# Router on raw mixed rows, with the norm and modulation folded into its matrix and bias, and normed rows made by ScalarE and GpSimd

## The chip, the cores and the metric

One core of a Trainium2 chip. The metric is the device time of one execution in microseconds. The engines are PE (TensorE), DVE (VectorE), ACT (ScalarE), POOL (GpSimd) and SP (SyncE, which here only issues transfers). Each runs its own list of instructions in order, and semaphores join them.

## The reference, cut to what matters

A sequence of 512 tokens of width 1024 passes a mixer (attention and a state-space model side by side) and then a mixture of 32 experts, of which each token takes four. The change lies between the two:

```python
x = x + g1 * mix                                          # x1 in the kernel
h2 = rms_norm(x, norm2_w) * (1.0 + sc2) + sh2             # rms over the 1024 columns
logits = h2 @ router_w + router_b                         # 32 experts
top_vals, top_idx = lax.top_k(logits, 4)
gates = softmax(top_vals)
# rows of h2, sorted by expert, padded to blocks, go through the expert's MLP;
# x = x + g2 * (sum over the four of gate * expert output)
```

## The kernel before

The tokens are four tiles `t` of 128 rows. All arithmetic is float32, and each float32 matmul shows as two matmul instructions in the trace.

*Mixer's end.* PE multiplies the concatenated outputs with `w_out` in two halves for each tile (`mix_part`): the attention half early, the state-space half in `mix(0)` to `mix(3)` (L1889), 8 matmuls each. Between them lie the GLU matmuls (L1876), ahead of which PE waits until `norm_router_loaded` says that `glu_w`, `norm2_w`, `router_w` (`rw`) and `router_b` (`rb`) have landed, and the sums of squares for the state-space norm (L1886, a 128x128 weight and one column each). DVE's `mix_rows(t)` (L1414) scales, gates and adds: then `x1[:, t]` is ready.

*Norm and router.* For each tile ACT squares and sums `x1` and takes the root (`x1_root`, which also stores the `x1` rows for the program's end). DVE's `norm_rows` (L1425) makes `h2`: the reciprocal, a pass with `(1 + sc2) * norm2_w` (in `mod[:, 2]`), a pass adding `sh2` (in `mod[:, 1]`). `h2` has room for two tiles, so tile `t` waits until tile `t - 2` is stored and turned. ACT's `h2_out` issues the store of the rows to `h2_rows` in HBM and copies PE's transposes (`h2_turn`, L1894) to `h2T`; PE's `router` multiplies with `rw` in four column groups, ACT's `logit_parts` copies the partial sums, and PE's `logits` adds the groups up. DVE's `choose(t)` (L1434) adds `rb`, takes the four best and writes one-hots (`oh4`) and `mask`.

*Ordering.* With the counts of the first two tiles DVE's `order_positions` (L1373) ranks the experts; PE's matmuls L1940 to L1950 count and turn for it. `eat` (L1456) tells SP which expert comes next, which releases chunk 12 of the weights (L542). After `choose(3)` come the slots of rows in blocks, POOL's gather of `h2` rows by index (L781), and the loop over blocks of 32 rows.

*Experts.* Their weights, 384 MB, stream through 24 slots of 1 MB on SP's queue. The first 12 chunks are loaded during the mixer's end; later ones wait for `eat`, for the gather, and then for slots that become free (`w_used`).

Each engine's order around the change is written out by hand. DVE's and PE's lists before:

```python
mix_rows(0); mix_rows(1); norm_rows(0); mix_rows(2); norm_rows(1); mix_rows(3)       # DVE
norm_rows(2); choose(0); norm_rows(3); choose(1); choose(2); order_positions(); choose(3)
mix(0); mix(1); mix(2); h2_turn(0); mix(3); router(0); h2_turn(1); logits(0)         # PE
router(1); h2_turn(2); logits(1); router(2); h2_turn(3); logits(2)
# counts of tiles 0 and 1, router(3), the ordering's matmuls, logits(3)
```

Of the kernel before, what the change touches and what calls it, by code (L numbers as in the profile page):

```python
# [32 lines left out]
P = 128  # L33
# [111 lines left out]
def program(nc, I, out):  # L145
# [8 lines left out]
    with ctx:  # L154
# [132 lines left out]
        warm = pack("table_warm", [P, 2], kept=1)  # L287

# [58 lines left out]
        def w_half(slot, i):  # L347
# [16 lines left out]
          mixer_w_loaded mixer_s_loaded norm_router_loaded xr_loaded  mix_mm x1_ready x1_stored h2_ready h2_stored0 h2_stored1 h2_tr h2_ev  # L364
          rp_mm lgT_ready r_mm lg_ready g_exp route_in rank_mm part_mm blocks_ready consts2 bias_src bias_ready sel_ready
          oh_ready idx_mm idx_ready idx_next idx_out xs_loaded idx_sum scat_ready xs_tr x_ev
          w_used g_min g_sg lin_step act_ready act_tr act_ev y2_ev y2_stored
          fin_rows0 fin_rows1 fin_rows2 fin_done fin_stored""".split()
# [3 lines left out]
        fin_loaded = [(s["fin_rows0"], 16), (s["fin_rows1"], 0), (s["fin_rows2"], 0)] + [  # L372
# [26 lines left out]
        def _(sp):  # L399
# [110 lines left out]
            sp.dma_start(rb[:], I["router_b"][0].partition_broadcast(P)).then_inc(s["norm_router_loaded"], 16)  # L510
            def chunk(n, e=None):
# [73 lines left out]
        def _(pool):  # L585
# [184 lines left out]

            pool.wait_ge(s["x1_ready"], NT)
# [37 lines left out]
        def _(act):  # L809
# [226 lines left out]
            def logit_parts(t):  # L1036

                act.wait_ge(s["rp_mm"], t + 1)
                if t:
                    act.wait_ge(s["r_mm"], t)  # L1040
# [40 lines left out]
        def _(dve):  # L1081
# [316 lines left out]
            dve.wait_ge(s["norm_router_loaded"], 64)  # L1398
            dve.wait_ge(s["mod_loaded"], 32 + 64)
            ch(dve.scalar_tensor_tensor(mod[:, 2], mod[:, 2], 1.0, n2w[:], ALU.add, ALU.mult))  # L1400
# [44 lines left out]
            norm_rows(0)  # L1445
            mix_rows(2)
            norm_rows(1)
# [149 lines left out]
        def _(pe):  # L1597
# [275 lines left out]
            pe.wait_ge(s["norm_router_loaded"], 64)  # L1873
# [20 lines left out]
            def h2_turn(t):  # L1894
                pe.wait_ge(s["h2_ready"], t + 1)
# [5 lines left out]
                for k in range(KT):  # L1901
                    last = tr(bank[4 + k // 4][:, (k % 4) * P:(k % 4) * P + P], h2[:, t % 2, k * P:(k + 1) * P], ident[:])
                last.then_inc(s["h2_tr"], 1)

            def router(t):
                pe.wait_ge(s["h2_ev"], 2 * (t + 1))
                if t:
                    pe.wait_ge(s["lgT_ready"], t)
                for k in range(KT):
# [10 lines left out]
            pe.wait_ge(s["mixer_s_loaded"], 16)  # L1920
            pe.wait_ge(s["s5_done"], 4)
# [4 lines left out]
            h2_turn(0)  # L1926
# [180 lines left out]
```

## Time and profile before

| | |
|---|---|
| time, median of three runs | 1538.32 us (1536.62 to 1540.86) |
| the profiled execution | 1532.81 us, of which the span on the page is 1531.1 us |
| PE busy | 90% of the span |
| DVE, ACT, POOL busy | 34%, 20%, 29% |
| DMA | 493 MB, 322 GB/s over the span |

Durations here are from the one profiled execution. Times in a row are from the start of its span, in microseconds unless marked ns. Shares of busy time are averages over stages: the mixer takes about the first 435 us, the routing some 30 us, the experts the rest.

### The profile page before, as it was taken

The page shows a single profiled execution, that of the slowest core. Times are in us where ns is not written, and L with a number is a line of the kernel's source. Part 1 is how long each engine was busy: PE and PEld are TensorE (multiplying, and loading weights), DVE is VectorE, ACT ScalarE, POOL GpSimd, SP SyncE. Part 2 cuts the span into 40 slices and gives each one's busy share as a digit, 9 for nine tenths or more (in the row PEclk, how much of TensorE's full clock was granted, in tenths as well). Part 3 has the DMA queues.
Part 4 walks back from the last instruction along what each step waited for, and adds up shares of the span by engine and source line. Part 5 has one row for each costly group of instructions (what it writes and reads, how often), then busy time and mean ns, then how long its engine had stood idle before and what let it go on. Part 6 is the DMA issues. An engine that isn't in the chain of part 4 may idle for free.

```text
span 1531.1 us, 45583 instructions
## 1 busy us (share of the span) xinstructions
PE 1381.9 (90%) x18649; PEld 776.6 (51%) x18649; DVE 526.9 (34%) x1333; ACT 302.2 (20%) x840; POOL 450.4 (29%) x653
## 2 busy tenths in 40 slices
PE   2899999999969999999999889698999989899990
PEld 1446555456445545555555445254545545455550
DVE  3798546763384212222222112121212112122225
ACT  4223256562221101111111011010101111111110
POOL 4056998906501211221121112021111111121120
PEclk9899999999978999999999999699999999999995
DMA  9642145756467799999999999999999999999977
GB/s 251 231 55 56 55 97 166 236 171 196 177 260 299 319 391 377 377 415 415 412 415 395 417 416 374 415 415 415 388 414 394 415 417 415 416 414 416 415 295 275
DMA packets 108753, 493.45 MB, mean 322 GB/s; under 512 B 18032, under 2 KB 22432, under 8 KB 72064
## 3 DMA queue, kind: packets, MB, share of 16 engines
q1 hardware_dynamic: 98336, 468.55, 79.2%
q0 software_dynamic: 8416, 16.98, 3.0%
q10 hardware_dynamic: 1888, 6.30, 1.2%
q8 instruction: 86, 1.41, 0.4%
q14 instruction: 27, 0.22, 0.0%
HBM read 474.18 MB, written 17.84 MB: 321 GB/s over the span
## 4 chain that ended last, share of the span: by engine, by line
PE 60%; DMA 20%; DVE 8%; SPq 7%; ACT 3%; issue 1%; ACTq 0%; DVEq 0%; POOLq 0%
PE bank L2020 25%; PE bank L2002 14%; DMA w_split<-mlp_w 10%; DMA w_ring<-mlp_w 6%; SPq L521 5%; PE bank L1847 4%; PE bank L1678 4%; SPq L524 3%; PE bank L1773 2%; PE bank L2038 2%; PE bank L1995 2%; DMA x_all<-x 1%; DVE in_ops L1085 1%; DMA ada_half<-ada_w 1%; PE bank L1782 1%
## 5 line engine op out<-in xcount | busy, mean ns | idle before, releaser
L2020 PE MATMUL bank<-w_ring,xs_T 128*32 128x256 f32 x10240 | 595.8, 387 | 10.7 <-DMA w_ring<-mlp_w 10.5
L2020 PEld LDWEIGHTS bank<-w_ring,xs_T 128*32 128x32 f32 x10240 | 331.2, 112 | 237.0 <-DMA w_ring<-mlp_w 17.5
L2002 PE MATMUL bank<-w_ring,act_T 128*32 128x256 f32 x4416 | 279.5, 388 | 25.6 <-DMA w_ring<-mlp_w 25.6
L1551 DVE TENSOR_SCALAR glu<-bank 128x128 f32<-128x128 f32 x160 | 46.7, 292 | 461.3 <-PE bank L2020 461.3
L2002 PEld LDWEIGHTS bank<-w_ring,act_T 128*32 128x32 f32 x4416 | 127.5, 110 | 117.6 <-issue 21.6
L1060 ACT ACTIVATE bank<-glu 128x128 f32<-128x128 f32 x160 | 44.5, 278 | 719.3 <-DVE glu L1551 719.3
L803 POOL DMA_INDIRECT ys_rows<-y_rows_sb,row_idx x80 | 82.6, 1032 | 304.8 <-DVE y_rows_sb L1085 300.2
L795 POOL COPY row_idx<-row_table 128x1 int32 x80 | 16.4, 205 | 461.6 <-PE bank L1989 448.8
L1085 DVE TENSOR_TENSOR y_rows_sb<-bank,gate_quarters 128x256 f32<-128x256 f32 x80 | 34.0, 425 | 341.7 <-PE bank L2002 341.7
L781 POOL DMA_INDIRECT xs<-h_rows,row_idx x82 | 85.8, 1046 | 85.9 <-POOL row_idx L795 53.0
L1678 PE MATMUL bank<-dense_ring,h_T 128*128 128x512 f32 x192 | 83.3, 593 | 0.7 <-ACT kpad L900 0.7
L1064 ACT ACTIVATE act_T<-bank 128x128 f32<-128x128 f32 x160 | 44.4, 278 | 185.1 <-PE bank L2038 185.1
L1995 PE MATMUL bank<-b_cat,expert_sel 96*32 96x256 bf16 x960 | 72.4, 285 | 0.7 <-ACT xs_T L1056 0.6
L1773 PE MATMUL bank<-qk_T,q_masked 128*128 128x512 f32 x128 | 64.6, 628 | 1.7 <-ACT q_masked L956 1.7
L2002 PE MATMUL bank<-w_split,act_T 128*32 128x256 f32 x704 | 49.7, 403 | 13.2 <-DMA w_split<-mlp_w 13.2
L1678 PEld LDWEIGHTS bank<-dense_ring,h_T 128*128 128x128 f32 x192 | 36.2, 190 | 44.9 <-issue 44.0
L1308 DVE TENSOR_REDUCE att_small<-bank 128x1 f32<-128x512 f32 x64 | 41.2, 686 | 49.3 <-PE bank L1773 49.0
L2038 PEld LDWEIGHTS bank<-ident,lin 128*128 128x128 f32 x160 | 22.3, 140 | 66.2 <-DVE lin L1085 64.5
L2038 PE MATMUL bank<-ident,lin 128*128 128x128 f32 x160 | 52.8, 330 | 0.1
L1555 DVE SCALAR_TENSOR_TENSOR lin<-lin,glu 128x128 f32<-128x128 f32 x160 | 46.8, 292 | 5.7
L1085 DVE TENSOR_TENSOR lin<-lin,bank 128x128 f32<-128x128 f32 x160 | 45.9, 287 | 5.6 <-ACT bank L1060 0.2
L1552 DVE TENSOR_SCALAR lin<-bank 128x128 f32<-128x128 f32 x160 | 45.0, 281 | 0.0
(389 smaller groups left out, 1393.9 us busy)
## 6 DMA issues: line engine op xcount, KB each, us to landing
w_ring<-mlp_w SPq DMA_DIRECT2D x368, 1024.0 KB, 20.8
ada_half<-ada_w SPq DMA_DIRECT2D x16, 1024.0 KB, 5.3
w_split<-mlp_w SPq DMA_DIRECT2D x32, 512.0 KB, 20.0
dense_ring<-w_in SPq DMA_DIRECT2D x4, 2048.0 KB, 9.8
dense_ring<-ada_w SPq DMA_DIRECT2D x3, 2048.0 KB, 30.4
final_rows<-ys_rows SPq DMA_DIRECT2D x4, 1024.0 KB, 13.2
final_rows<-ys_rows SPq DMA_DIRECT2D x2, 2048.0 KB, 14.7
ada_slab<-ada_w SPq DMA_DIRECT2D x1, 2048.0 KB, 39.8
```

The costliest lines, as they stand in the source:

```text
L521: sp.dma_start(wring[slot][:], src).then_inc(w_loaded[slot], 16)
L781: pool.indirect_dma_start(out=xs[:], out_offset=None, in_=h2_v, in_offset=bass.IndirectOffsetOnAxis(ap=numbers, axis=0), bounds_check=last ...
L803: pool.indirect_dma_start(out=ys_v, in_=ysb[:], in_offset=None, out_offset=bass.IndirectOffsetOnAxis(ap=idx[:, 3:4], axis=0), bounds_check ...
L1085: return dve.tensor_tensor(o, a, b_, op)
L1555: dve.scalar_tensor_tensor(l, l, 1.0, g, ALU.add, ALU.mult).then_inc(s["lin_step"], 1)
L1678: last = mm(bk[:], hT[:, k, t * P:(t + 1) * P], ring[:, slot, k, :], start=(k == 0), stop=(k == KT - 1))
L1773: mm(score_bank(n, c)[:], qm[:, t % 2, g % 4, g // 4, :], qkT[:, 1, g // 4, :], start=True, stop=True).then_inc(s["sc_mm"], 1)
L1847: last = mm(bank[(0 if part else 4) + 2 * (t % 2) + k][:], cat_s[:, c, t * P:(t + 1) * P] if part else cat_a[t][:, c, :], wout[part][:, c, ...
L1995: mm(bk[BLK * j:BLK * j + BLK, 0:ZW], selE[:, e:e + 1].to_broadcast([96, BLK]), bcat[:, first + ZW * j:first + ZW * j + ZW], start=True, s ...
L2002: last = mm(bk[BLK * j:BLK * j + BLK, 0:ZW], x(h0 + i), w_half(SLOT[n], i)[:, ZW * j:ZW * j + ZW], start=False, stop=(stop and i == 1))
L2020: last = mm(bank[q][BLK * j:BLK * j + BLK, 0:ZW], x_part(k), w_half(SLOT[n], q)[:, ZW * j:ZW * j + ZW], start=False, stop=(k == KT - 1))
L2038: last = tr(bank[4 + q][:, h * P:(h + 1) * P], lin[:, q, h * P:(h + 1) * P], ident[:])
```

## The change

The router's product no longer waits for the normed rows. With `r` the reciprocal root of a row, `h2 @ rw + rb` equals `r * (x1 @ (w * rw)) + (sh2 @ rw + rb)`, where `w = (1 + sc2) * norm2_w` belongs to the rows of `rw`. So:

- SP loads `sh2`, `sc2` and `norm2_w` a second time as columns (`mcol`, 128 partitions by 24 words, word by word), on the same semaphore, which PE and DVE now await at 96.
- PE multiplies the `sh2` columns, broadcast to a 128x128 weight, with the unscaled `rw` into bank 7, ahead of `mix(0)` (8 matmuls of 32 columns). DVE waits for it, adds it to `rb`, scales `rw` by `w`, and tells PE (`rw_ready`).
- PE turns `x1` in place of `h2`. `choose` multiplies by the row's `r` and adds `rb`.
- ACT makes `h2 = r * x1` (`h2_scale`), POOL multiplies by `mod[:, 2]` and adds `mod[:, 1]`, and SP stores the rows; ACT issued that store before. `h2_scale(2)` and `h2_scale(3)` wait for the stores of tiles 0 and 1.
- `order_positions` stands after `choose(1)` and ahead of `choose(2)`; the lists of DVE and ACT change by it.

Three old semaphores make room for the three new ones; two loads at the program's end signal on semaphores of its beginning.

```diff
@@ SP
+            sp.dma_start(mcol[:, 0:2], dram["mod_rows"][0, D:3 * D].rearrange("(a k p) -> p a k", a=2, p=P)).then_inc(s["norm_router_loaded"], 16)
+            sp.dma_start(mcol[:, 2], I["norm2_w"][0].rearrange("(k p) -> p k", p=P)).then_inc(s["norm_router_loaded"], 16)
...
             for n in range(10, 12):
                 chunk(n)
+            for t in range(NT):
+                sp.wait_ge(s["h2_ready"], t + 1)
+                sp.dma_start(dram["h2_rows"][t * P:(t + 1) * P, :], h2[:, t % 2, :]).then_inc(s[f"h2_stored{t % 2}"], 16)
             sp.wait_ge(s["mix_mm"], 2 * NT)
@@ POOL
+            for t in range(NT):
+                pool.wait_ge(s["h2_scaled"], t + 1)
+                ch(pool.tensor_tensor(h2[:, t % 2], h2[:, t % 2], mod[:, 2], ALU.mult))
+                pool.tensor_tensor(h2[:, t % 2], h2[:, t % 2], mod[:, 1], ALU.add).then_inc(s["h2_ready"], 1)
             pool.wait_ge(s["x1_ready"], NT)
             ch(pool.memset(xs[:], 0.0))
@@ ACT
-            def h2_out(t):
-                act.wait_ge(s["h2_ready"], t + 1)
-                act.dma_start(dram["h2_rows"][t * P:(t + 1) * P, :], h2[:, t % 2, :]).then_inc(s[f"h2_stored{t % 2}"], 16)
+            def h2_scale(t):
+                act.wait_ge(s["r_ready"], t + 1)
+                if t >= 2:
+                    act.wait_ge(s[f"h2_stored{t % 2}"], 16 * (t // 2))
+                act.activation(h2[:, t % 2], x1[:, t], ACT.Identity, scale=sq_s[:, 5 * t + 4:5 * t + 5]).then_inc(s["h2_scaled"], 1)
+
+            def turn_out(t):
                 act.wait_ge(s["h2_tr"], t + 1)
...
             x1_root(0)
             x1_root(1)
-            h2_out(0)
+            turn_out(0)
             x1_root(2)
             logit_parts(0)
-            h2_out(1)
+            h2_scale(0)
+            turn_out(1)
+            logit_parts(1)
+            h2_scale(1)
             x1_root(3)
-            logit_parts(1)
-            for t in range(2, NT):
-                h2_out(t)
-                logit_parts(t)
+            h2_scale(2)
+            turn_out(2)
+            h2_scale(3)
+            logit_parts(2)
+            turn_out(3)
+            logit_parts(3)
@@ DVE
+            ch(dve.scalar_tensor_tensor(mcol[:, 3], mcol[:, 1], 1.0, mcol[:, 2], ALU.add, ALU.mult))
+            dve.wait_ge(s["r_mm"], 1)
+            ch.free(tt(rb[:], rb[:], bank[7][:, 0:E], ALU.add))
+            ch(tt(rw[:], rw[:], bc(mcol[:, 3], 2, E, [P, KT, E]), ALU.mult))
+            dve.nop().then_inc(s["rw_ready"], 1)
             ch(dve.scalar_tensor_tensor(mod[:, 2], mod[:, 2], 1.0, n2w[:], ALU.add, ALU.mult))
...
-            def norm_rows(t):
+            def root_rows(t):
                 dve.wait_ge(s["m_rt"], t + 1)
-                ch(dve.reciprocal(SQ(t, 4), SQ(t, 3)))
-                if t >= 2:
-                    dve.wait_ge(s[f"h2_stored{t % 2}"], 16 * (t // 2))
-                    dve.wait_ge(s["h2_tr"], t - 1)
-                ch(dve.scalar_tensor_tensor(h2[:, t % 2], x1[:, t], SQ(t, 4), mod[:, 2], ALU.mult, ALU.mult))
-                tt(h2[:, t % 2], h2[:, t % 2], mod[:, 1], ALU.add).then_inc(s["h2_ready"], 1)
+                dve.reciprocal(SQ(t, 4), SQ(t, 3)).then_inc(s["r_ready"], 1)
 
             def choose(t):
-                dve.wait_ge(s["r_mm"], t + 1)
-                tt(lg[:], bank[7][:, 0:E], rb[:], ALU.add).then_inc(s["lg_ready"], 1)
+                dve.wait_ge(s["r_mm"], t + 2)
+                dve.wait_ge(s["r_ready"], t + 1)
+                dve.scalar_tensor_tensor(lg[:], bank[7][:, 0:E], SQ(t, 4), rb[:], ALU.mult, ALU.add).then_inc(s["lg_ready"], 1)
...
             mix_rows(3)
-            norm_rows(2)
+            root_rows(2)
             choose(0)
-            norm_rows(3)
             choose(1)
+            root_rows(3)
+            order_positions()
             choose(2)
-            order_positions()
             dve.wait_ge(s["part_mm"], 3)
             dve.tensor_copy(eat[:], bank[1][:, 0:E]).then_inc(s["blocks_ready"], 1)
             choose(3)
@@ PE
             pe.wait_ge(s["mixer_s_loaded"], 16)
+            pe.wait_ge(s["norm_router_loaded"], 96)
+            pe.wait_ge(s["xp_read"], 2 * NT)
+            for k in range(KT):
+                last = mm(bank[7][:, 0:E], mcol[:, 0, k:k + 1].to_broadcast([P, P]), rw[:, k, :], start=(k == 0), stop=(k == KT - 1))
+            last.then_inc(s["r_mm"], 1)
             pe.wait_ge(s["s5_done"], 4)
...
-                    last = tr(bank[4 + k // 4][:, (k % 4) * P:(k % 4) * P + P], h2[:, t % 2, k * P:(k + 1) * P], ident[:])
+                    last = tr(bank[4 + k // 4][:, (k % 4) * P:(k % 4) * P + P], x1[:, t, k * P:(k + 1) * P], ident[:])
```

## Rows read from the trace of the kernel before

**Rows 1.** The page: transfer rate in 40 slices, and the chain's shares

```profile
GB/s 251 231 55 56 55 97 166 236 171 196 177 260 299 319 391 377 377 415 415 412 415 395 417 416 374 415 415 415 388 414 394 415 417 415 416 414 416 415 295 275
...
PE 60%; DMA 20%; DVE 8%; SPq 7%; ACT 3%; issue 1%; ACTq 0%; DVEq 0%; POOLq 0%
```

**Rows 2.** Waits of SP's queue from 340 to 560: total us, times, longest

```profile
SPq L542 <- DVE expert_at L1456: 39.1, 1, 39.1
```

**Rows 3.** Chain of waits, whole span: start, us, what; within the expert stage

```profile
786.15 19.04 DMA w_split<-mlp_w
```

**Rows 4.** Chain of waits, from the GLU matmuls to the last choice

```profile
379.37 13.73 PE bank L1876 x32
...
399.97 3.88 PE bank L1886 x32
403.85 23.67 PE bank L1847 x48
...
428.39 6.88 PE bank L1847 x16
...
438.08 1.30 DVE h_tile L1431
...
447.17 0.20 DVE logits L1085
...
450.62 0.23 DVE visit_rows L1385
...
452.25 0.20 DVE logits L1085
...
453.54 0.38 DVE mask L1442
```

**Rows 5.** Timeline of PE: start, us, line, operation, output and inputs, idle before

```profile
440.68 1.97 PE L1902 MATMUL bank<-ident,h_tile 128*128 128x128 f32 x8 [2.00 <-DVE h_tile L1085]
442.44 0.47 PE L1918 MATMUL bank<-row_of,logit_parts 128*128 128x32 f32 x2
443.82 1.08 PE L1911 MATMUL bank<-h_T,router_w 128*32 128x128 f32 x16 [0.91 <-ACT h_T L1033]
```

**Rows 6.** Windows: length, busy by engine, granted clock, DMA share, GB/s

```profile
403.00:403.40 0.40, 0.40 (x3) 0.40 (x3) 0.40 (x1) 0.00 (x0) 0.40 (x4) 0.50 0.00 0
...
409.50:410.00 0.50, 0.50 (x2) 0.19 (x1) 0.00 (x0) 0.00 (x0) 0.00 (x0) 0.82 1.01 426
...
420.60:435.00 14.40, 14.40 (x41) 6.61 (x39) 10.44 (x12) 3.97 (x8) 0.00 (x0) 1.00 1.01 410
```

**Rows 7.** Tile dcol: its loads (ns, first and last start) and time to landing

```profile
L611 POOL DMA_DIRECT2D dcol<-s_d x8: 628/628/669, 8.9 to 13.3; - x8
...
DMA to landing us min/median/max: 15.8/17.3/19.1
```

**Rows 8.** Timeline of ACT behind the last mixer matmuls

```profile
435.90 0.28 ACT L1041 ACTIVATE logit_parts<-bank 128x128 f32<-128x128 f32 x1 [3.79 <-PE bank L1911]
...
436.90 1.09 ACT L1033 ACTIVATE h_T<-bank 128x512 f32<-128x512 f32 x2 [0.71 <-PE bank L1902]
...
438.37 1.06 ACT L1024 ACTIVATE x_squares_out<-x_tile 128x1024 f32<-128x1024 f32 x1 [0.39 <-DVE x_tile L1085]
```

**Rows 9.** Lines L626 and L628 on POOL: ns min/median/max, starts, shapes

```profile
L626 POOL TENSOR_TENSOR out_ops<-cp,powers x10: 1056/1058/1390, 94.3 to 126.1; 128x512 f32<-128x512 f32 x10
...
L628 POOL TENSOR_TENSOR out_ops<-out_ops,tmp_pool x5: 2354/2377/2864, 98.9 to 128.3; 128x1024 f32<-128x1024 f32 x5
```

**Rows 10.** Line L1030, the four stores of h2 rows: time to landing

```profile
DMA to landing us min/median/max: 2.6/2.6/7.7
```

**Rows 11.** Tile o_norm on DVE: one PSUM input, then two inputs in SBUF

```profile
L1278 DVE TENSOR_TENSOR o_norm<-bank,sum_recip x4: 680/686/692, 251.8 to 344.8; 128x512 f32<-128x512 f32 x4
L1085 DVE TENSOR_TENSOR o_norm<-o_norm x4: 681/731/1801, 254.8 to 345.5; 128x512 f32<-128x512 f32 x4
```

**Rows 12.** Timeline of POOL: the first gather

```profile
457.94 1.15 POOL L781 DMA_INDIRECT xs<-h_rows,row_idx  x1 [19.59 <-POOLq L780]
```

More of the change, by code:

```diff
@@ L287, in program @@
         warm = pack("table_warm", [P, 2], kept=1)
+        mcol = pack("mod_columns", [P, 4, KT])
         oh4 = at("onehot4", 148, [P, NT, TOPK, E])
@@ L363, in program @@
           y_mm y_sq y_cube y_sig y_done y_tr y_ev g_mm g_sig s_act s_sq s5_done
-          mixer_w_loaded mixer_s_loaded norm_router_loaded xr_loaded  mix_mm x1_ready x1_stored h2_ready h2_stored0 h2_stored1 h2_tr h2_ev
+          mixer_w_loaded mixer_s_loaded norm_router_loaded xr_loaded  mix_mm x1_ready x1_stored rw_ready r_ready h2_scaled h2_ready h2_stored0 h2_stored1 h2_tr h2_ev
           rp_mm lgT_ready r_mm lg_ready g_exp route_in rank_mm part_mm blocks_ready consts2 bias_src bias_ready sel_ready
-          oh_ready idx_mm idx_ready idx_next idx_out xs_loaded idx_sum scat_ready xs_tr x_ev
+          oh_ready idx_mm idx_ready idx_out xs_loaded idx_sum scat_ready xs_tr x_ev
           w_used g_min g_sg lin_step act_ready act_tr act_ev y2_ev y2_stored
-          fin_rows0 fin_rows1 fin_rows2 fin_done fin_stored""".split()
+          fin_rows0 fin_done fin_stored""".split()
         s = {n: sem(n) for n in names}
@@ L371, in program @@
         w_loaded = [sem(f"w_loaded{c}") for c in range(SLOTS)]
-        fin_loaded = [(s["fin_rows0"], 16), (s["fin_rows1"], 0), (s["fin_rows2"], 0)] + [
+        fin_loaded = [(s["fin_rows0"], 16), (s["slab_loaded"], 16), (s["c_loaded"], 16)] + [
             (ring_sem[0], 48), (ring_sem[1], 160), (ring_sem[2], 160)]
@@ L1039, in logit_parts @@
                 if t:
-                    act.wait_ge(s["r_mm"], t)
+                    act.wait_ge(s["r_mm"], t + 1)
                 act.activation(lgT[:], bank[6][:, 0:P], ACT.Identity).then_inc(s["lgT_ready"], 1)
@@ L1396, in list_experts @@
                 ch.sync()
-            dve.wait_ge(s["norm_router_loaded"], 64)
+            dve.wait_ge(s["norm_router_loaded"], 96)
             dve.wait_ge(s["mod_loaded"], 32 + 64)
+            ch(dve.scalar_tensor_tensor(mcol[:, 3], mcol[:, 1], 1.0, mcol[:, 2], ALU.add, ALU.mult))
[3 more added lines that the diff above has]
+            dve.nop().then_inc(s["rw_ready"], 1)
             ch(dve.scalar_tensor_tensor(mod[:, 2], mod[:, 2], 1.0, n2w[:], ALU.add, ALU.mult))
@@ L1444, in _ @@
             mix_rows(1)
-            norm_rows(0)
+            root_rows(0)
             mix_rows(2)
-            norm_rows(1)
+            root_rows(1)
             mix_rows(3)
-            norm_rows(2)
+            root_rows(2)
             choose(0)
-            norm_rows(3)
             choose(1)
+            root_rows(3)
+            order_positions()
             choose(2)
-            order_positions()
             dve.wait_ge(s["part_mm"], 3)
@@ L1892, in mix, with x1_turn @@
                 mix_part(t, 1)
-            def h2_turn(t):
-                pe.wait_ge(s["h2_ready"], t + 1)
+            def x1_turn(t):
+                pe.wait_ge(s["x1_ready"], t + 1)
                 if t == 0:
@@ L1908, in router @@
                     pe.wait_ge(s["lgT_ready"], t)
+                else:
+                    pe.wait_ge(s["rw_ready"], 1)
                 for k in range(KT):
@@ L1920, in _ @@
             pe.wait_ge(s["mixer_s_loaded"], 16)
+            pe.wait_ge(s["norm_router_loaded"], 96)
+            pe.wait_ge(s["xp_read"], 2 * NT)
+            for k in range(KT):
+                last = mm(bank[7][:, 0:E], mcol[:, 0, k:k + 1].to_broadcast([P, P]), rw[:, k, :], start=(k == 0), stop=(k == KT - 1))
+            last.then_inc(s["r_mm"], 1)
             pe.wait_ge(s["s5_done"], 4)
@@ L1925, in _ @@
             mix(2)
-            h2_turn(0)
+            x1_turn(0)
             mix(3)
             router(0)
-            h2_turn(1)
+            x1_turn(1)
             logits(0)
             router(1)
-            h2_turn(2)
+            x1_turn(2)
             logits(1)
             router(2)
-            h2_turn(3)
+            x1_turn(3)
             logits(2)
@@ L1944, in _ @@
             router(3)
-            pe.wait_ge(s["route_in"], 4)
+            pe.wait_ge(s["route_in"], 3)
             for i in range(PMAX):
@@ L1948, in _ @@
             last.then_inc(s["part_mm"], 1)
-            pe.wait_ge(s["route_in"], 5)
+            pe.wait_ge(s["route_in"], 4)
             mm(bank[1][:, 0:E], eB[:], ordm[:], start=True, stop=True).then_inc(s["part_mm"], 1)
```

1 line of the change is left out of this document (removed).

## The prediction

> **What bounds the kernel now.** I read the page first. The chain that ended last is PE and DMA by turns, and from the routing on the core moves some 415 GB/s nearly to the end [rows 1]: the expert weights, 32 times 12 MB, set the pace there. The queue view then shows what starts that stream: SP stands 39.1 us in front of chunk 12 of the weights until DVE has written `eat`, the last third of the routing [rows 2]; the later chunks hang on the gather behind it. A wait for weights deep in the stream (19 us at 786) ends with a transfer, not with work of an engine [rows 3]. So whatever moves the end of the routing moves the stream and the end of the program by as much; nothing behind it has slack that a later start could use, as every load there is released by the routing or by blocks that follow it. The question is when `choose(3)`, the last choice of experts, ends, and for that I followed the chain of waits from the GLU matmuls to there [rows 4].
>
> In that stretch PE alone is on the path from 379.37 to 435.27 but for short steps: GLU, the sums of squares (399.97), three mixer groups in one row (403.85), the fourth (428.39). I call 435.27, the end of the fourth, E. From E on the path is mostly DVE: `mix_rows(3)`, `norm_rows(2)` (two passes like that of 1.30 at 438.08, some 2.5), the choices, the ordering of experts, and `choose(3)`, which ends at 453.92 = E + 18.65.
>
> **The bias pass of PE (adds, ahead of E).** Eight matmuls with a 128x128 weight and 32 columns stand in PE's order behind the sums of squares and ahead of `mix(0)`, where PE has no idle time: all of it is on the path. Each call shows as two instructions. The nearest rows: a logits pair took 0.47 at 1.2 GHz [rows 5], so 8 x 0.47 = 3.8; the sums of squares, also one 128x128 weight for each matmul, took 3.88 for 32, which gives 1.9 for 16 at 2.4 GHz. The granted clock decides. It stood at 0.50 of full by 403.0, while PE ran the one-column matmuls without a gap, and rose again only at about 409.6, after 5.8 us of wide mixer matmuls [rows 6]. The pass starts at 403.85, so it runs at 1.2 GHz: 3.8. If the clock still rose at 409.6, `mix(0)`, which would start at 407.7, would spend 1.9 us at the low level where it spends 5.8 now; at half speed that gives back half of 3.9, and the net would be 1.9. The row I take it to be nearest to is the stretch of narrow matmuls during which the clock fell: such work does not bring it back. So 3.8, bounds 1.9 and 3.9 (a row of 8 transposes, also one 128x128 weight each, took 1.97 at the low level [rows 5]; twice that is 3.9).
>
> **DVE ahead of E.** It now waits for the bias pass, then adds it to `rb`, scales `rw` (256 elements), and only then does the old constants (one pass over 1024 columns, as 438.08 in [rows 4], and small ones). Queued behind that wait are `sel_ready`, on which GpSimd's tables wait, and `mix_rows(0)`. But `mix_rows(0)` waits for PE's `mix(0)`, 6.9 us of matmuls behind the bias pass, and `rw` is first read at E. Cost nothing; without that cover, the length of these steps, some 2.5 us by that row (an estimate).
>
> **The two loads by SP.** `mcol` is 3072 single words, issued behind `rb` at about 360.2. PE waits for them ahead of the GLU matmuls (379.4), which is on the path. The nearest row is `dcol`: eight loads of 512 words, issued from 8.9 to 13.3, landing up to 19.1 us after issue [rows 7], so 4096 words within 23.5 us while other loads ran; 3072 at that pace take 18 us and land at 378. I take nothing; the upper bound is 360.2 + 23.5 - 379.4 = 4.3.
>
> **Behind E: what DVE gives and what ScalarE and GpSimd get.** DVE loses two passes over 1024 columns for each tile (2.5 us, four times). `root_rows` keeps the reciprocal, `choose` folds the scale into the add. In their place, for each tile: an ACT pass from `x1` (a square of that shape took 1.06 [rows 8]), two GpSimd passes, and a store that SP issues once GpSimd is done. The new waits matter more than the work. `h2` has two halves, so ACT's `h2_scale(2)` waits until tile 0 is stored and `h2_scale(3)` until tile 1 is. Behind `h2_scale(3)` in ACT's order stands `logit_parts(2)`; PE's `logits(2)` waits for that; behind `logits(2)` in PE's order stand the matmuls that count the chosen; and `order_positions` on DVE waits for these. So GpSimd's pace gets into the routing.
>
> GpSimd's price: its multiply of 512 columns took 1.058, an add of 1024 took 2.377 [rows 9]. A tile is 2 x 1.06 + 2.38 = 4.5 us, bounds 4.2 (both passes as the multiply) and 5.7 (the longest of each). A store of 512 KB landed 2.6 us after issue, 7.7 when it met the weight prefetch [rows 10]; that prefetch had the DMA engines full until 435 (share 1.01 [rows 6]), and by then it has ended. I take 2.6.
>
> From E, in us: ACT's `logit_parts(0)` at 0.63 (435.90 now [rows 8]) takes 0.28, `h2_scale(0)` 1.06: 2.0. GpSimd tile 0 until 6.5, tile 1 until 11.0 (ACT delivered it at 5.2, after the copy of the transposes, 1.09, `logit_parts(1)` and a wait for PE). The store lands at 13.7. `h2_scale(3)` 14.8, `logit_parts(2)` 15.1, logits 0.47, the counting matmuls 0.3 (an estimate from the logits pair): 15.9. `order_positions`: from 447.17 to 450.85 one choice and the ordering take 3.68, a choice alone 1.67 (452.25 to 453.92), so 2.0, plus two small DVE steps of 0.2: 18.3. `choose(2)`, now behind it, 20.0; `eat` 0.2; `choose(3)` 21.8. Against 18.65 that is **+3.2**.
>
> **DVE beside GpSimd.** Tile 2 keeps GpSimd busy until 15.5 and tile 3 until 20.0, so the ordering and `choose(2)` run wholly beside tile 3. DVE steps with two inputs in SBUF took 0.69 to 0.73 as a rule and up to 1.80 during GpSimd's scan, one with an input in PSUM at most 0.69 [rows 11]: the extra is about one GpSimd pass. Three such steps lie on the path (the rank lookup, the visit one-hot, the one-hot of `choose(2)`) against two passes of 2.1 and 2.4. From 0 to 4.5; I take half, **+2.2**.
>
> The Trainium skill, SBUF — State Buffer, section Who interferes with whom, states more: with two SBUF inputs on DVE and a GpSimd instruction that reads SBUF, the second to issue is blocked until the first is through. By it the upper end would hold; the 1.80 row agrees with one whole pass, the medians don't show how often it is met.
>
> **Sum.** 3.8 + 3.2 + 2.2 = 9.2. The profiled execution took 1532.81 (span 1531.1): 1542.0 on its terms. It was 5.5 below the median of the runs shown, 1538.32, which the result is compared with: **1547.5**. GpSimd ends tile 3 at E + 20 and its store at 22.7; the first gather, at 457.94 or E + 22.7 now [rows 12], moves to about 28, so the move of the store to SP is hidden, with 5 us to spare. SP's four new waits stand ahead of chunk 12, which `eat` releases at 20.2 anyway.
>
> **Rivals.** *The port in full*: DVE's ordering is held through both passes of tile 3. For it: the 1.80; against: the medians. 3.8 + 3.2 + 4.5 = 11.5: 1549.8. It is the case that the rule of the Trainium skill above gives.
> *Not slower, the stores never hold ACT.* Place: `h2_scale(2)`, which ACT could reach at about E + 7.0 (`h2_scale(1)` ends at 5.2; the issue, square and root of tile 3 are some 1.8). It decides there: if tile 0 is stored by then, with two passes in 2.4 us, 1.2 each, the scale (1.06), the copy (1.09), PE's router and turn at the low clock (1.08 and 1.97 [rows 5]), logits and counts (0.8) end at 13.0, and `choose(3)` at 18.9, +0.3, with GpSimd out of DVE's way early. With the bias at 1.9 to 3.8: 1540.5 to 1542.4, within what a measurement can tell. Against: GpSimd's rows are twice that long.
> *The relief carries*: DVE was the bound, ACT's passes fit into its idle time, and two normings of 2.5 come back whole: -5.1, with the bias at 1.9: 1535.1, still within the bound; if PE's wait behind E covers the bias as well, 1533.2, just faster. For it: DVE is the engine of the path behind E. Against: ACT does the new pass ahead of the copy that PE waits for.
> *The words land late*: +4.3 more, 1551.8.
>
> **How the numbers follow.** Forecast 0.52, port 0.18, stores never hold 0.13, relief 0.10, late words 0.05, other 0.02. A measurement of this kernel can tell about 0.3% (4.6 us) from no change. Forecast, port and late words are slower: 0.75, with a little of the rest 0.76. Within: 0.18. Faster: 0.06, half of the relief. The range takes in the third case and the bounds of the sum: low 1541, high 1553 (3.9 + 3.2 + 4.5 and 1.2 us more for each of two tiles are 14.0, 1552.3).
>
> **What would show it.** Right: a row of 16 narrow matmuls of about 3.8 ahead of the mixer; ACT's third 1024-column scale starting some 2.6 us after GpSimd's second pass ends, not when ACT is free; the counting matmuls about E + 16; `choose(3)` at E + 22 to 26. Wrong: GpSimd passes near 1 us, no idle time of ACT ahead of the scales, a clock that is up when `mix(0)` starts, or a stream that starts later and still ends at the old time.

## The result and the profile after

The changed kernel took 1552.82 us (median of five runs, 1548.36 to 1553.81) against 1538.32 for the kernel before: slower by a ratio on record of 1.0105, 95% interval 1.0063 to 1.0147 (the two medians divided give 1.0094). The direction was forecast; 1547.5 was 5.3 us short.

The profiled execution took 1553.81 us (span 1552.0), 21.0 more than that of before. Cut at the two marks of the prediction, E (the end of the last mixer matmul) and the end of `choose(3)`, and at the first GLU matmul, the two profiles are:

| stretch | before | after | difference | forecast |
|---|---|---|---|---|
| start to first GLU matmul | 379.2 | 392.0 | +12.7 | 0 |
| GLU to E | 56.05 | 57.8 | +1.7 | +3.8 |
| E to end of `choose(3)` | 18.65 | 26.7 | +8.05 | +5.4 |
| `choose(3)` to end of span | 1077.2 | 1075.6 | -1.6 | 0 |

Over the two stretches that the change touches, 9.8 us were lost where 9.2 were forecast, but not where: 2.1 less ahead of E and 2.65 more behind it. The 12.7 lie ahead of anything that was changed.

The chain of waits of after, from E on (start, us, what), against [rows 4]:

```profile
449.73 0.62 PE bank L1933 x16
450.37 0.28 ACT logit_parts L1055
450.65 1.04 ACT h_tile L1042
...
451.77 2.90 POOL h_tile L779
454.74 2.48 POOL h_tile L780
457.22 2.31 POOL h_tile L779
459.60 2.35 POOL h_tile L780
461.97 2.67 DMA h_rows<-h_tile
...
465.78 0.27 ACT logit_parts L1055
466.09 0.63 PE bank L1940 x2
466.72 0.17 PE bank L1967 x2
466.96 0.15 DVE rank_cols L1395
...
467.24 1.79 DVE rank_cmp L1397
...
469.38 2.32 DVE rank_onehot L1400
...
476.05 0.38 DVE mask L1462
```

Before, DVE and PE took turns here. Now four GpSimd passes and a store stand in the chain, and behind them two steps on 32x32 elements that take 1.79 and 2.32 us. DVE's timeline of before has the same two at 0.23:

```profile
449.01 0.23 DVE L1378 TENSOR_SCALAR rank_cmp<-rank_keys,rank_cols 32x32 f32<-32x32 f32 x1
...
449.60 0.23 DVE L1381 TENSOR_SCALAR rank_onehot<-iota_e,rank_cols 32x32 f32<-32x32 f32 x1
```

The timelines of ACT (the two scalings that wait for a store) and of POOL (the two passes over tile 3, then its idle time until the gather) show both in detail; the bracket is the idle time ahead and what ended it:

```profile
459.95 1.15 ACT L1042 ACTIVATE h_tile<-x_tile,sq_small 128x1024 f32<-128x1024 f32 x1 [3.85 <-DMA h_rows<-h_tile]
...
464.73 1.15 ACT L1042 ACTIVATE h_tile<-x_tile,sq_small 128x1024 f32<-128x1024 f32 x1 [2.65 <-DMA h_rows<-h_tile]
...
466.64 2.35 POOL L779 TENSOR_TENSOR h_tile<-h_tile,modulation 128x1024 f32<-128x1024 f32 x1
469.07 2.34 POOL L780 TENSOR_TENSOR h_tile<-h_tile,modulation 128x1024 f32<-128x1024 f32 x1
...
480.45 1.15 POOL L791 DMA_INDIRECT xs<-h_rows,row_idx  x1 [8.79 <-POOLq L790]
```

`rank_cmp` ends at 469.03 and GpSimd's pass at 468.99; `rank_onehot` ends at 471.70 and the next pass at 471.41. DVE waits for a pass to end, twice.

PE's timeline ahead of E shows the bias pass (L1946), right behind the sums of squares (L1906):

```profile
412.55 3.72 PE L1906 MATMUL bank<-ones,sq_T 128*128 128x1 f32 x32
416.13 3.60 PE L1946 MATMUL bank<-router_w,mod_columns 128*128 128x32 f32 x16
419.54 13.01 PE L1867 MATMUL bank<-w_out,cat_s 128*128 128x512 f32 x26
```

The 12.7 us show in PE's timeline 250 us earlier, at the matmuls that prepare the scan's chunks (64 columns each). Before first, then after:

```profile
125.74 7.33 PE L1695 MATMUL bank<-u_chunks,in_ops 128*128 128x64 f32 x64 [1.38 <-ACT in_ops L872]
132.90 0.61 PE L1685 MATMUL bank<-ident,qk_stage 128*128 128x128 f32 x4
133.35 7.26 PE L1695 MATMUL bank<-u_chunks,in_ops 128*128 128x64 f32 x64
```

```profile
126.61 11.51 PE L1715 MATMUL bank<-u_chunks,in_ops 128*128 128x64 f32 x64 [1.38 <-ACT in_ops L882]
137.91 1.06 PE L1705 MATMUL bank<-ident,qk_stage 128*128 128x128 f32 x4
138.77 13.75 PE L1715 MATMUL bank<-u_chunks,in_ops 128*128 128x64 f32 x64
```

The same matmuls behind the same 1.38 us of idle time. In the windows from 120 to 160 us (length, busy by engine, granted clock, DMA share, GB/s), before and after, the granted clock is 1.00 and 0.66 on average: after spent part of this window at the level of 1.2 GHz, before stayed at 2.4.

```profile
120.00:160.00 40.00, 37.45 (x207) 26.23 (x206) 33.83 (x48) 12.21 (x24) 28.41 (x33) 1.00 0.23 53
```

```profile
120.00:160.00 40.00, 38.07 (x186) 33.24 (x184) 23.42 (x30) 11.22 (x21) 16.99 (x25) 0.66 0.23 53
```

### The profile page after: what moved, and what is told of

Same layout as the page of the kernel before. It is cut to its first block, busy times and chain, and to the rows that moved or that the text cites. A ratio compares the mean times of both kernels' runs of the same rounds, so it can differ in the third digit from the quotient of the medians.

```text
span 1552.0 us, 45632 instructions
## 1 busy us (share of the span) xinstructions
PE 1390.2 (90%) x18665; PEld 790.7 (51%) x18665; DVE 525.6 (34%) x1328; ACT 306.3 (20%) x844; POOL 465.8 (30%) x661
## 4 chain that ended last, share of the span: by engine, by line
PE 64%; DMA 18%; SPq 8%; DVE 4%; ACT 3%; issue 1%; POOL 1%; ACTq 0%; DVEq 0%; POOLq 0%
PE bank L2047 25%; PE bank L2029 14%; DMA w_split<-mlp_w 11%; PE bank L1698 5%; SPq L524 5%; PE bank L1867 4%; DMA w_ring<-mlp_w 3%; SPq L527 3%; PE bank L1793 2%; PE bank L1690 2%; PE bank L2065 2%; PE bank L2022 2%; PE bank L1715 2%; DMA x_all<-x 1%; DMA ada_half<-ada_w 1%
```

## The experiments

**Is the early fall of the clock the change's doing?** Both kernels again, and both with a filler: three dummy matmuls of 256 columns into the idle time ahead of the chunk inputs.

```diff
+            pe.wait_ge(s["q_ev"], 1)
+            for i in range(3):
+                mm(bank[0][:, 0:256], ident[:], hT[:, i, 0:256], start=True, stop=True)
             pe.wait_ge(s["u_loaded"], 16 + 16 * STEPS)
```

> The kernel before, unchanged. Of the 21.0 us between the two profiled executions, 12.7 lie ahead of the GLU matmuls, where both run the same work: PE's chunk-input matmuls (64 columns) took 11.5 and 13.6 us in the changed kernel, at the low clock, and 7.3 and 7.1 before. Theory A, chance: whether the clock falls at that point differs from one execution to the next of either kernel; then this kernel's times spread over some 8 to 12 us between executions, or its profile here shows the low clock there (GLU matmuls at about 392 rather than 379). Theory B, the change brings it: GLU matmuls at 379 +- 2 again, and the times within 3 us of 1538.

> The changed kernel, unchanged. From the GLU matmuls to the last choice of experts it took 84.3 us in its first profile, against 74.6 before: 9.8. Theory A: the stage is 84 +- 1.5 again, the GLU matmuls start anywhere from 379 to 392, and against the kernel before on this chip the medians are 8 to 11 us apart. Theory B: GLU matmuls at 391 to 393 again and the medians 13 to 16 us apart.

> The kernel before with three matmuls of 256 columns (1.3 us, results unused) in PE's idle time of 1.4 us ahead of the chunk inputs. Theory A: the clock holds there in every execution, GLU matmuls at 379 to 380, and the median falls by up to 8 us (from 1538 towards 1533), by as much as the low clock had a part in the executions before. Theory B: no change, 1538 +- 2, since nothing fell there in this kernel.

> The changed kernel with the same three matmuls. Theory A and B both: the chunk inputs run at the full clock (7.3 us for a row of 64), GLU matmuls at 379 to 381, and the median falls by up to 12 us. Theory A: it ends 8 to 11 us above the kernel before with the filler, that being what the stage behind costs by itself. If the chunk inputs stay at the low clock, the gap is not what lets the clock fall.

| kernel | median us (lowest to highest, runs) | ratio to before, interval |
|---|---|---|
| before, beside these | 1539.11 (1519.44 to 1547.67, 35) | |
| before again | 1541.32 (1520.57 to 1546.67, 10) | 1.0001 (0.9946 to 1.0055) |
| after again | 1545.24 (1532.33 to 1556.32, 12) | 1.0050 (1.0005 to 1.0095) |
| before with filler | 1526.82 (1522.66 to 1534.93, 11) | 0.9951 (0.9915 to 0.9988) |
| after with filler | 1539.64 (1532.00 to 1547.03, 12) | 1.0048 (1.0011 to 1.0084) |

The fall is not the change's doing. The kernel before has it too: its profile here took 1540.6 us of span with a granted clock of 0.62 from 120 to 160. Its 35 runs stand in two groups, 10 up to 1531.2 and 25 from 1535.7; those of after again too, six up to 1541.84 and six from 1548.64. Over all profiles of this case the clock fell at the chunk inputs in seven of ten without the filler, of either kernel, and in none of six with it. By the medians the filler alone is worth 12 us to the kernel before; the median of two groups says little, and by the ratio on record it is 7.5. Only the two kernels with the filler, without that fall in any profile, are compared by their medians: the change costs 1539.64 - 1526.82 = 12.8 us, more than the 9.2 forecast and the 8 to 11 expected here, less than the 14.5 recorded. After again was within its expectation for the stage (84.5 us from GLU to `choose(3)`) and missed it in time: its median lies 6.1 above that of before, not 8 to 11.

**Which part of E to `choose(3)` is whose?** In the three profiles of after (with the filler or without) this stretch is 26.7 us each time, in the four of before 18.6, so one profile is enough to read an edit from. The first moves ScalarE's scalings up:

```diff
 x1_root(0); x1_root(1)
+h2_scale(0)
 turn_out(0); x1_root(2)
+h2_scale(1)
-logit_parts(0); h2_scale(0); turn_out(1); logit_parts(1); h2_scale(1); x1_root(3)
+logit_parts(0); turn_out(1); logit_parts(1); x1_root(3)
-h2_scale(2); turn_out(2); h2_scale(3); logit_parts(2)
+h2_scale(2); turn_out(2); logit_parts(2); h2_scale(3)
 turn_out(3); logit_parts(3)
```

> The changed kernel with ScalarE's four h2 scalings moved up in its program order: tile 0 behind the second root, tile 1 behind the third, tiles 2 and 3 behind the fourth root and the third piece of logit parts. Read: the stretch from the end of the last mixer matmul (E) to the end of choose(3), 26.68 us in each of the three profiles of the changed kernel and 18.64 us in each of the three of the kernel before. Theory: the 8.04 us are GpSimd's pace (4.7 us a tile, eight passes on end from E + 2.0 to E + 21.7) reaching the path in two ways, through ScalarE's wait for the stored half (3.85 and 2.65 us of idle) and through VectorE's small steps held to the end of a GpSimd pass (3.65 us); with GpSimd begun some 11 us sooner (at E - 9 or so) tile 1 is made by E + 3 and both go: 19 to 23 us. Rival (the stretch is set by the counts' own chain of turns, router and logits, which the change made longer): 25 to 27 us. Cost that the theory admits: GpSimd passes now lie beside the x1 addition of tile 3, which may be held by 1 us.

Measured 20.1 us: 6.6 of the 8.05 went. ScalarE stood at no store any more, and GpSimd ended at E + 16.3 in place of 21.7. Not all holds went; three DVE rows of this run (`x1` of tile 2 off the path, then the ordering on it):

```profile
443.76 3.23 DVE L1104 TENSOR_TENSOR x_tile<-x_tile,mix_tmp 128x1024 f32<-128x1024 f32 x1
461.77 1.95 DVE L1400 TENSOR_SCALAR rank_onehot<-iota_e,rank_cols 32x32 f32<-32x32 f32 x1
464.51 1.87 DVE L1404 COPY visit_rows<-rank_values 32x128 f32<-32x128 f32 x1
```

**Does the form of the instruction decide what is held?**

```diff
-ch(dve.tensor_scalar(cmpc[:], keyr[:], COL(0), None, ALU.is_lt))
+ch(dve.scalar_tensor_tensor(cmpc[:], keyr[:], COL(0), ones[0:E, 0:E], ALU.is_lt, ALU.mult))
```

and likewise `rankoh` and `looked`.

> The changed kernel with three steps of order_positions written as scalar_tensor_tensor with a second operand of ones or a factor of 1: the rank comparison and the rank one-hot (both tensor_scalar before, 1.78 and 2.31 us beside GpSimd where they took 0.23 each in the kernel before) and the product rank_looked (tensor_tensor). Their values stay the same. Theory: on VectorE the tensor_scalar, tensor_tensor and cast forms are held until GpSimd's running pass ends, while scalar_tensor_tensor, max8, find_index8, reduce and reciprocal run beside it unhindered; then the three take 0.25 to 0.4 us each and E to choose(3) falls by the 3.65 us to about 23.0 us (26.68 without the edit). Rival (any VectorE instruction that meets a GpSimd pass is slowed, whatever its form): the three take 1.5 to 2.5 us again and the stretch stays at 26 to 27 us.

Measured 26.4 us: my theory fell. Two of the rewritten steps were held just the same (the third came when GpSimd's passes were over), but a step of the same form ahead of them was not:

```profile
470.58 0.17 DVE L1396 SCALAR_TENSOR_TENSOR rank_keys<-bank,iota_e 32x32 f32<-32x32 f32 x1
470.78 1.79 DVE L1397 SCALAR_TENSOR_TENSOR rank_cmp<-rank_keys,rank_cols,ones 32x32 f32<-32x32 f32 x1
...
472.93 2.06 DVE L1400 SCALAR_TENSOR_TENSOR rank_onehot<-iota_e,rank_cols,ones 32x32 f32<-32x32 f32 x1
```

GpSimd's passes ran from 470.19 to 472.53 and from 472.61 to 474.95. `rank_keys` began 0.4 us into a pass and took 0.17; one of its operands is in a PSUM bank. `rank_cmp`, both operands in SBUF, waited for that pass to end.

**Or the place of the operands?** The ordering's small tables go into free columns of PSUM bank 3:

```diff
-ch(dve.scalar_tensor_tensor(keyr[:], bank[3][0:E, 0:E], float(E), iotaE[0:E, :], ...
-ch(dve.tensor_scalar(cmpc[:], keyr[:], COL(0), None, ALU.is_lt))
+ch(dve.scalar_tensor_tensor(keyP, bank[3][0:E, 0:E], float(E), iotaE[0:E, :], ...
+ch(dve.tensor_scalar(cmpc[:], keyP, COL(0), None, ALU.is_lt))
```

and likewise the one-hot (from a copy of iota in PSUM), the lookup and the rank values.

> The changed kernel with the small tables of order_positions (rank keys, iota, rank one-hot, rank values) kept in free columns of a PSUM bank, so that each of its VectorE steps reads at most one operand from SBUF; one 32x32 copy of iota into PSUM and one 32x6 copy back are added. The run with other forms showed that a scalar_tensor_tensor with both operands in SBUF is held like a tensor_scalar (1.79 and 2.06 us), while the scalar_tensor_tensor beside it that reads one operand from PSUM took 0.17 us in the middle of a GpSimd pass. Theory now (what is held is what needs a second SBUF stream, whatever the form's name): rank_cmp, rank_onehot, rank_looked and the visit copy take 0.15 to 0.4 us each although a GpSimd pass runs; order_positions takes 2.4 to 3.0 us in place of 6.1. The next held step is then the cast of choose(2), until GpSimd's last pass ends at E + 21.7, so that E to choose(3) is 24.0 to 25.0 us (26.68 without the edit). Rival (any step that meets a pass is held): the steps take 1.5 to 2.4 us again, 26 to 27 us.

Measured 24.4 us. The same steps, again beside a GpSimd pass (468.39 to 470.73):

```profile
468.98 0.24 DVE L1399 TENSOR_SCALAR rank_cmp<-bank,rank_cols 32x32 f32<-32x32 f32 x1
469.58 0.25 DVE L1402 TENSOR_SCALAR bank<-bank,rank_cols 32x32 f32<-32x32 f32 x1
470.62 0.28 DVE L1406 COPY visit_rows<-bank 32x128 f32<-32x128 f32 x1
...
471.67 0.20 DVE L1461 MAX8 max<-logits 128x8 f32<-128x32 f32 x1
...
472.19 1.24 DVE L1463 CAST ixf<-ix 128x8 f32<-128x8 uint32 x1
```

The ordering is held no more, and the next cast from SBUF to SBUF, that of `choose(2)`, is: it ends at 473.43, GpSimd's last pass (470.81 to 473.15) at 473.15. `max8` ahead of it also has its data in SBUF and ran beside the same pass unheld, in 0.20 us. So neither the place of the data nor the form decides alone: held were copies, casts and `tensor_scalar` steps from SBUF to SBUF, and two-tensor steps with both inputs in SBUF.

**ScalarE's wait by itself.** Two more halves of `h2`, so that no scaling waits for a store:

```diff
-                if t >= 2:
-                    act.wait_ge(s[f"h2_stored{t % 2}"], 16 * (t // 2))
-                act.activation(h2[:, t % 2], x1[:, t], ...
+                act.activation((h2, h2b)[t // 2][:, t % 2], x1[:, t], ...
```

> The changed kernel with four h2 tiles in place of two, so that ScalarE never waits for a store of h2; GpSimd's passes stay as they are, eight on end to E + 21.7. It takes the two causes apart. Theory (the two stand in series, and the hold lasts as long as GpSimd's passes): ScalarE's 3.85 and 2.65 us of idle go, the counts come some 4.5 us sooner (at about E + 12.7 in place of E + 17.2), but each held step of order_positions now waits through another pass, and the order is complete only when GpSimd ends: 25.0 to 26.7 us from E to choose(3). Rival (ScalarE's wait is the greater part and what comes behind it moves up with it): 21.5 to 22.7 us.

Measured 25.5 us. The counts were there at E + 12.5 in place of 17.2, 4.8 sooner, and 3.5 of that were given back: four steps of the ordering are held where two were.

```profile
449.00 1.82 DVE L1398 TENSOR_SCALAR rank_cmp<-rank_keys,rank_cols 32x32 f32<-32x32 f32 x1
...
451.18 2.06 DVE L1401 TENSOR_SCALAR rank_onehot<-iota_e,rank_cols 32x32 f32<-32x32 f32 x1
453.28 2.44 DVE L1105 TENSOR_TENSOR rank_looked<-rank_look,rank_onehot 32x192 f32<-32x192 f32 x1
...
456.12 2.13 DVE L1405 COPY visit_rows<-rank_values 32x128 f32<-32x128 f32 x1
```

**GpSimd nearly free.** Its passes over 32 columns:

```diff
-ch(pool.tensor_tensor(h2[:, t % 2], h2[:, t % 2], mod[:, 2], ALU.mult))
+ch(pool.tensor_tensor(h2[:, t % 2, 0:32], h2[:, t % 2, 0:32], mod[:, 2, 0:32], ALU.mult))
```

> The changed kernel with GpSimd's two passes over each h2 tile cut to 32 of its 1024 columns; left out is the modulation of the other 992 columns of the h2 rows (the router's part is whole). Theory (all of the 8.04 us from E to choose(3) comes from GpSimd's pace): the stretch is 18.0 to 20.0 us, no ScalarE idle on a store, all tensor_scalar steps at 0.23 us. Rival (part of it is the four scalings of 1.14 us that now stand in ScalarE's order): 20 to 22 us. It is also the measure of what the change could give at best if GpSimd cost nothing.

Measured 17.7 us, 0.3 below the range and 0.9 below the kernel before: all of the 8.05 is GpSimd's, and as ScalarE's list stands the rest of the change (DVE's relief and the new order of steps) is worth 0.9 us behind E.

**The bias pass and the clock between GLU and E.**

```diff
-            for k in range(KT):
-                last = mm(bank[7][:, 0:E], mcol[:, 0, k:k + 1].to_broadcast([P, P]), rw[:, k, :], ...
+            mm(bank[7][:, 0:E], mcol[:, 0, 0:1].to_broadcast([P, P]), rw[:, 0, :], start=True, stop=True)
```

> The changed kernel with one of the eight bias matmuls (one of the eight 128-row parts); left out is the rest of the folded bias, so the logits lack it. Read: first GLU matmul to E, 57.78 us in all three profiles of the changed kernel with 6.8 us at half clock; 56.05, 54.38 and 52.68 us in the three of the kernel before, with 6.8, 3.4 and 0 us at half clock in that stretch. Theory 1 (the fall comes ahead of the bias and its length is the same, the matmuls alone are the price): 55.9 to 56.3 us, with 6.8 us at half clock now lying on the mixer. Theory 2 (the bias matmuls of 32 columns bring the fall or hold it): 52.7 to 54.4 us, with at most 3.4 us at half clock. E to choose(3) stays at 26.7 us in both.

Measured 56.27 us with a granted clock of 0.94, as by theory 1. But taken over all kernels the stretch doesn't look like chance alone. Windows from GLU to E, of before again, before with filler, and after:

```profile
394.36:448.73 54.37, 54.37 (x157) 26.14 (x159) 23.13 (x32) 14.32 (x25) 23.82 (x64) 0.97 0.55 222
```

```profile
375.64:428.31 52.67, 52.67 (x157) 25.56 (x159) 23.14 (x32) 14.32 (x25) 23.84 (x64) 1.00 0.54 215
```

```profile
391.95:449.73 57.78, 57.78 (x173) 29.71 (x175) 18.76 (x31) 14.33 (x25) 23.79 (x64) 0.94 0.53 210
```

Four profiles of before give 52.7, 52.7, 54.4 and 56.1 us (clock 1.00, 1.00, 0.97, 0.94); nine with the whole bias pass in its place give 57.8 five times (0.94) and 59.4 four times (0.91). So, with the filler in, the bias pass was moved away from the one-column matmuls of the sums of squares, ahead of the last attention mixer tile:

```diff
+            pe.wait_ge(s["xp_read"], 6)
+            for k in range(KT):
+                last = mm(bank[5][:, 0:E], mcol[:, 0, k:k + 1].to_broadcast([P, P]), rw[:, k, :], ...
+            last.then_inc(s["r_mm"], 1)
             mix_part(3, 0)
```

> The changed kernel with the filler, and with the eight bias matmuls moved from behind the sums of squares to ahead of the last attention mixer tile (into bank 5), so that the one-column matmuls of the sums of squares (3.6 us) and the 32-column ones of the bias (3.5 us) no longer stand back to back. First GLU matmul to E was 57.8 or 59.4 us in all nine profiles with the bias pass, with 6.8 or 10.2 us at half clock, and 52.68, 52.68, 54.38 and 56.05 us in the four of the kernel before, with 0, 0, 3.4 and 6.8 us. Theory 1 (the bias lengthens the stretch of narrow matmuls from 3.6 to 7.1 us, and that is what makes the fall sure and longer): the bias passes at full clock in 1.7 to 2.0 us, the stretch is 54.3 to 54.8 us with 0 us at half clock, or 56.0 to 56.5 with 3.4. Theory 2 (the clock falls after the sums of squares wherever the bias stands): 57.5 to 59.5 us. E to choose(3) stays at 26.7 us. In time: 1536 to 1538 us by theory 1, where the changed kernel with the filler had 1539.6, and 1539 to 1541 by theory 2.

Measured 56.16 us and 1536.04 (1531.19 to 1543.00, 12 runs), ratio to before 1.0006, interval 0.9973 to 1.0040. The bias pass on PE's timeline, and the window from GLU to E:

```profile
390.82 1.87 PE L1903 MATMUL bank<-router_w,mod_columns 128*128 128x32 f32 x16
```

```profile
377.09:433.25 56.16, 56.16 (x173) 27.95 (x175) 18.78 (x31) 14.32 (x25) 24.62 (x64) 0.97 0.54 214
```

Twice the shortfall of the granted clock times the length is the time at 1.2 GHz: about 3.4, 7 and 10 us in stretches of 56.2, 57.8 and 59.4. Taking half of each away leaves some 54.4 in all three, 1.7 above the 52.7 of before at full clock. With the bias ahead (this run and the last one below) the time at 1.2 GHz was 3.4 us, with it in its place 7 or 10. So the bias pass itself costs 1.7 us, and where it stood right behind the sums of squares, the stretch at 1.2 GHz was the longer one in nine profiles of nine. That its place is the cause is not shown: two profiles have it elsewhere, the short-bias run had 0.94 with one of the eight matmuls, before had 0.94 once in four, and its two profiles at 1.00 are the two with the filler. What makes the clock fall, here and at the chunk inputs, stays open.

**Mended.** Early scalings, the ordering's tables in PSUM and the filler together; the kernel before with the filler a second time; and with the bias ahead and the cast of the indices written into PSUM as well:

```diff
-                ch(dve.tensor_copy(ixf[:], ix8[:]))
+                ch(dve.tensor_copy(bank[3][:, 320:328], ix8[:]))
```

> The changed kernel with three edits together: the h2 scalings moved up (E to choose(3) was 20.09 us with that alone), the order_positions tables in PSUM, and the filler ahead of the chunk inputs. Theory: rank_onehot (1.95 us) and the visit copy (1.87 us) of the run with early scalings fall to 0.25 us each, so E to choose(3) is 16.8 to 18.5 us, about what the narrow passes gave (17.74) and at or below the 18.64 of the kernel before. What is left of the change's price is the bias pass (1.5 us) and the clock between GLU and E (0 to 3.6 us): some 2 to 5 us slower than the kernel before with the same filler, so 1528 to 1534 us where that has 1527, and a ratio of 0.993 to 0.999 to the kernel before. Rival (the relief of VectorE brings more than the bias pass costs): faster than the kernel before with the filler.

> The kernel before with the filler alone, again: if three dummy matmuls keep the clock up through the chunk inputs (14.9 us in place of 26 to 27), 1523 to 1532 us in nearly all runs and a ratio of 0.990 to 0.997 to the kernel before, whose own runs spread over 1519 to 1548. If the earlier gain was chance, the ratio is 0.997 to 1.003 and the runs spread as those of the kernel before do.

> The run of three edits (scalings early, order tables in PSUM, filler: 1529.8 us) with two more: the bias matmuls ahead as in the other run of this call, and the cast of the chosen experts' indices written into PSUM, so that the cast (held for 2.59 us in choose(2) there) and the comparison behind it read one SBUF operand at most. Theory: choose(2) is held no more and E to choose(3) falls from 18.81 to 16.2 to 17.2 us; GLU to E is 54.3 to 56.5 us if the bias no longer brings the clock down. Sum 70.5 to 73 us against 71.3 of the kernel before with the filler: a tie with it, 1525 to 1529 us, ratio to the kernel before 0.992 to 0.998. Rival: some other step of VectorE or the router's chain on TensorE is late next, E to choose(3) stays at 18 to 19 us and the time at 1528 to 1531.

| kernel | median us (lowest to highest) | ratio to before, interval | GLU to E | E to `choose(3)` |
|---|---|---|---|---|
| three edits | 1529.76 (1525.99 to 1532.28) | 0.9962 (0.9931 to 0.9994) | 59.4 | 18.8 |
| before with filler | 1527.10 (1523.39 to 1532.83) | 0.9947 (0.9916 to 0.9979) | 52.7 | 18.6 |
| five edits | 1528.52 (1524.14 to 1533.15) | 0.9952 (0.9921 to 0.9984) | 56.2 | 16.5 |

Twelve runs each. The three edits missed their range by 0.3 us, through the cast of `choose(2)`, held for 2.59 us; written into PSUM, it took 0.17 beside a GpSimd pass, and the stretch is 16.5. The cast with three edits; then, with five, GpSimd's pass and the cast beside it:

```profile
452.82 2.59 DVE L1463 CAST ixf<-ix 128x8 f32<-128x8 uint32 x1
```

```profile
448.02 2.34 POOL L780 TENSOR_TENSOR h_tile<-h_tile,modulation 128x1024 f32<-128x1024 f32 x1
...
448.29 0.17 DVE L1463 CAST bank<-ix 128x8 f32<-128x8 uint32 x1
```

Then the change is worth 2.1 us behind E, and the bias pass with its clock takes it back: 72.7 us from GLU to `choose(3)` against 71.3. The five edits and the plain kernel with three dummy matmuls can't be told apart; by the ratios both are some 0.5% faster than the kernel before.

## Why the prediction was right and wrong

**What bounds it.** Right. The program's end moved with `choose(3)`; the rest of the span was 1075.6 us against 1077.2, and between 1068 and 1078 in every profile of this case. SP's waits and the store by SP were hidden as said: GpSimd was done at 471.4, the gather came at 480.45.

**Bias pass, 3.8.** The pass took 3.4 us from its first matmul to the mixer's first (416.13 to 419.54), at 1.2 GHz as chosen. In the two profiles that were to be compared the fall of the clock had the same length, so the net was 1.7: near the 1.9 that I had worked out for that case and not chosen. I had set [rows 6] as if before always fell there; two of its four profiles, those with the filler, don't. Over all profiles the means are 58.5 and 53.9, so the term is 4.6: 1.7 of work, the rest of clock. With the 8.05 behind E that makes 12.6, and the medians with the filler gave 12.8.

**The words of `mcol`.** Nothing, as taken: in the run with four halves, GLU began at 376.80, earlier than in before, and PE went into it from the mixer's matmuls without idle time. In the first profile of after they landed in 5.4 and 5.7 us, not 18; [rows 7] was too far a neighbour.

**ScalarE's wait, 3.2.** The mechanism was right, place by place, and the size short: tile 1's store landed at E + 14.9 (forecast 13.7), the counts were there at E + 17.2 (15.9). The missing 1.3 us are GpSimd's: 4.7 us for a tile in place of 4.5, and a first pass of 2.90 that met DVE's addition of `x1`, a collision I had not looked for. What the sum had not said is that this term and the next are not to be added as if apart: without the wait, 1.2 us are won, not 4.8. (Two small slips in the working change nothing: 11.0 and 2.6 make 13.6, and the longest passes of [rows 9] make 5.6 a tile, not 5.7.)

**DVE beside GpSimd, 2.2.** The step that failed: the hold cost 3.65 us, on other steps than I named, and with the 1.3 us above it carried `choose(3)` to E + 26.7, past the 22 to 26 that I had set as a sign. I named three steps with two SBUF inputs and halved two passes, since the medians of [rows 11] showed no hold. But of the four steps behind the 0.73, two ran after GpSimd's scan was over and one beside passes of 0.35 us; the one that met a pass of 1.4 us is the 1.80, and that was the row to take. And the list was wrong. `rank_cmp` and `rank_onehot` stream one SBUF input each and were held (1.79 and 2.32 us against 0.23 before), as in other runs the visit copy was (1.87, 2.13). By then GpSimd was done, and the three that I had named took 0.34, 0.31 and 0.29 us, unheld. Of the rivals, the port in full was nearest in size (4.5 for this term), with other steps than it named.

The Trainium skill, SBUF — State Buffer, section Who interferes with whom, states this as well, in the part that I had left out: besides steps with two SBUF inputs, a copy, cast or `tensor_scalar` can run in a mode that takes both of DVE's port pairs, one of which it shares with GpSimd, and then whichever engine comes second blocks until the first is through; with at most one SBUF input and outside that mode there is no contention. The runs agree: 1.79 us with both operands in SBUF, 0.24 with the streamed one in PSUM, beside the same kind of pass.

**The rivals.** *Stores never hold ACT* wanted GpSimd passes of 1.2 us; they were 2.35. *The relief carries* wanted two normings back whole, 5.1 us. With passes of 0.25 us the relief was 0.9, and with the five edits 2.1. One reason is in the chain of before: of the two normings behind E only `norm_rows(2)` stands in it. `norm_rows(3)` ended at 444.84, while PE, with the router of tile 2, was busy until 444.90.

**From span to time.** I compared with a median of three runs and took the kernel before as steady within 0.3%. It isn't: its runs spread by 28 us beside the experiments, in two groups, and one profile can't show that; this one happened to have no fall at the chunk inputs. The recorded difference of 14.5 is probably free of that chance all the same: all recorded runs of before (from 1536.62) and of after (from 1548.36) lie where the upper groups lie, though only the profiled runs show their clock. What it holds beyond the forecast 9.2 is then 2.65 behind E, 0.8 in the bias term over all profiles, and some 1.9 that no run places.

## What to carry to other kernels

A pass moved from VectorE to GpSimd is not off the path because GpSimd is idle: look at who waits for it (here ScalarE, through a buffer of two halves), and at the VectorE steps that run meanwhile, however small: a copy, cast or `tensor_scalar` from SBUF to SBUF, or a step with two tensors in SBUF, each cost up to a whole pass here. If the move has to be made, begin it early, or keep the small steps' operands in PSUM. Ahead of a comparison of a few microseconds, look at the granted clock in every stretch of both profiles: a fall in a stretch that nobody changed was as large here as the whole effect.

## What was not expected of the hardware

- A 32x32 `tensor_scalar` took 0.23 us alone and up to 2.31 beside a GpSimd pass of 2.35; with its streamed operand in PSUM 0.24 to 0.25 beside such a pass. A `max8` with its data in SBUF took its 0.20 there too.
- The hold works both ways: GpSimd passes of 2.35 us took 2.9 when they met a VectorE addition, and that addition took 1.93 and 3.23 in place of 1.23 when it came second.
- With three dummy matmuls of 256 columns ahead of them, 1.5 us in PE's idle time, 64-column matmuls kept the granted clock of 2.4 GHz through 15 us in six of six profiles; without the three they took 26 to 27 us in seven of ten.
